# Late gate pieces issued from GpSimd's queue, and the last product, update and store in two sets of columns

**Trace summary.** How to read it: one execution, slowest core, us unless ns; L and a number is a source line. 1 busy time by engine, 2 the same in 40 slices (tenths; PEclk the granted TensorE clock), 3 DMA queues, 4 the chain that set the end, 5 groups by cost and what they waited for, 6 DMA issues and landing times.

```text
span 426.7 us, 3580 instructions; the slowest of 8 cores (421.7 to 426.7 us)
## 1 busy us (share of the span) xinstructions
PE 313.3 (73%) x1266; PEld 116.5 (27%) x1266; DVE 186.0 (44%) x451; ACT 77.7 (18%) x182; POOL 86.0 (20%) x77
## 2 busy tenths in 40 slices
PE   1769899999999995868119656776565794666875
PEld 0258666633344221223102210221011120010211
DVE  0074634222330121034459568644885354444551
ACT  1023214151341100012302210300030000000020
POOL 1030000000000000001503543434434424443100
PEclk9999999999999998789657675865556578555597
DMA  8999999999999999999999999999999999999963
GB/s 222 335 340 342 319 342 336 339 323 351 344 329 348 343 344 339 326 344 341 334 351 343 342 341 323 340 338 333 334 346 345 334 305 333 339 340 341 346 188 109
DMA packets 20452, 138.82 MB, mean 325 GB/s; under 512 B 2561, under 2 KB 3009, under 8 KB 4306
## 3 DMA queue, kind: packets, MB, share of 16 engines
q1 hardware_dynamic: 10992, 71.28, 49.8%
q0 software_dynamic: 9216, 67.11, 46.1%
q10 hardware_dynamic: 226, 0.20, 0.1%
HBM read 138.32 MB, written 0.26 MB: 325 GB/s over the span
## 4 chain that ended last, share of the span: by engine, by line
DMA 48%; PE 39%; DVE 6%; issue 4%; ACT 1%; SPq 0%; POOL 0%; DVEq 0%; ACTq 0%; POOLq 0%
DMA uv<-in_experts,idx 37%; PE PS L413 10%; PE PS L389 7%; DMA raw<-in_o 7%; PE PS L720 4%; PE PS L482 4%; DMA raw<-in_mod 3%; DMA raw<-in_gt 2%; PE PS L600 2%; PE PS L599 2%; PE PS L460 1%; PE PS L440 1%; PE PS L641 1%; DVE wkv L299 1%; PE PS L530 1%
## 5 line engine op out<-in xcount | busy, mean ns | idle before, releaser
L720 PE MATMUL PS<-uv,diag 128*64 128x512 f32 x256 | 104.3, 914 | 76.9 <-DVE diag L1241 76.8
L371 POOL DMA_INDIRECT uv<-in_experts,idx x64 | 80.5, 1257 | 262.3 <-DVE idx L1144 147.9
L1234 DVE SCALAR_TENSOR_TENSOR uv<-uv,h2n 128x1024 f32<-128x1024 f32 x64 | 78.5, 1227 | 80.9 <-DMA uv<-in_experts,idx 80.5
L720 PEld LDWEIGHTS PS<-uv,diag 128*64 128x64 f32 x256 | 17.7, 180 | 154.1 <-DVE diag L1241 133.0
L919 ACT ACTIVATE dots<-dots 128x1 f32<-128x1 f32 x64 | 12.9, 202 | 170.8 <-DVE uv L1234 170.6
L389 PE MATMUL PS<-raw,silu_c 128*32 128x512 f32 x160 | 23.5, 691 | 14.3 <-DMA raw<-in_mod 14.3
L1241 DVE TENSOR_SCALAR diag<-stacked_i,dots,gate_w 128x64 f32<-128x64 f32 x64 | 20.0, 312 | 3.2 <-ACT dots L919 3.2
L482 PE MATMUL PS<-wkv,xT_all 128*128 128x192 f32 x96 | 18.4, 351 | 3.2 <-DVE wkv L299 3.2
L389 PE MATMUL PS<-raw,h2T 128*64 128x512 f32 x64 | 18.7, 735 | 0.8 <-ACTq L762 0.8
L482 PEld LDWEIGHTS PS<-wkv,xT_all 128*128 128x128 f32 x96 | 17.0, 206 | 6.5 <-DMA xT_all<-in_xT_all 4.8
L413 PE MATMUL PS<-raw,hT 128*64 128x512 f32 x72 | 16.5, 598 | 0.0
(11 more groups left out here) (249 smaller groups left out, 342.5 us busy)
## 6 DMA issues: line engine op xcount, KB each, us to landing
raw<-in_mod SPq DMA_DIRECT2D x20, 1024.0 KB, 21.3
raw<-in_pq SPq DMA_DIRECT2D x8, 1024.0 KB, 34.7
raw<-in_ga SPq DMA_DIRECT2D x4, 1024.0 KB, 23.8
xT_all<-in_xT_all SPq DMA_DIRECT2D x3, 1024.0 KB, 29.9
raw<-in_v SPq DMA_DIRECT2D x3, 1024.0 KB, 18.8
raw<-in_u SPq DMA_DIRECT2D x3, 1024.0 KB, 17.6
raw<-in_pa SPq DMA_DIRECT2D x3, 1024.0 KB, 21.4
raw<-in_o SPq DMA_DIRECT2D x3, 1024.0 KB, 27.5
```

The source lines that it names most:

```text
L371: nc.gpsimd.indirect_dma_start(out=uv[:, n % N_UV, :], out_offset=None, in_=inp["experts"], in_offset=bass.IndirectOffsetOnAxis(ap=idx[:, ...
L720: last = nc.tensor.matmul(half_rows(h, 6), diag[:, n % 8, :], uv[:, n % N_UV, D + h * CH:D + (h + 1) * CH], start=n == 0, stop=n == SLOTS - 1)
L1234: nc.vector.scalar_tensor_tensor(out=u, in0=u, scalar=1.0, in1=h2n[:, :], op0=ALU.mult, op1=ALU.mult, accum_out=dots[:, n:n + 1]).then_inc ...
```

**Old kernel.**

| | us |
|---|---|
| time, median of 3 runs | 428.88 (428.81 to 430.53) |
| the profiled execution, time | 428.64 |
| its span on the slowest core, 4 | 426.7 |
| spans of the 8 cores | 421.7 to 426.7 |
| TensorE busy | 313.3 (73%) |
| VectorE busy | 186.0 (44%) |
| GpSimd busy | 86.0 (20%) |
| ScalarE busy | 77.7 (18%) |
| moved by DMA | 138.82 MB, mean 325 GB/s |

**Computes.**

```python
hx2 = modulate(rms_norm(x, g_pre2), sh2x, sc2x)
x = x + gt2x * rms_norm(peer(hx2, w_pq, k1, k2, u_exp, v_exp), g_post2)

# gt2x: the sixth part of silu(c) @ w_mod + b_mod, one row of 1024 for all tokens
# peer, per token and head: the 16 best of 16 x 16 pairs of keys give 16 expert numbers idx, then
act = gelu(einsum('thkd,td->thk', u_exp[idx], xb))
return einsum('thk,thkd->td', gw * act, v_exp[idx])
```

**Modification.**

1. The third piece of the gate stays 1 MB and the fourth 512 KB; the fifth is cut in two (256 KB each), the last k tile's first and second set of 256 columns of each half. The host lays the last k tile out to suit.
2. The four late pieces are issued by GpSimd behind the last gather, not by SyncE. Each has a semaphore of its own. The wait for gather 62 is gone; each still waits for its place in the ring.
3. The gate's sum stands in two PSUM banks, 256 columns in each (`gate`), so all its matmuls have 256 columns instead of 512. `y_sums` comes ahead of all late pieces.
4. VectorE multiplies and adds the first set of columns when its last piece has been used, then the second. Each set is stored on its own, on both queues.
5. The filler matmuls come behind product 63 as well.

```diff
-UNREAD = range(SLOTS - 7, SLOTS - 1)
+UNREAD = range(SLOTS - 7, SLOTS)
...
-late = [("gt2", h) for h in range(2, 5)]
+late = [("gt2", h) for h in range(2, 6)]
+GATE_COLS = {0: (0, 2 * D), 1: (0, 2 * D), 2: (0, 2 * D), 3: (0, D), 4: (D, D + CH), 5: (D + CH, 2 * D)}
...
         @block.sync
-                if (c, h) == late[0]:
-
-                    sp.wait_ge(uv_in[(SLOTS - 2) % N_UV], 16 * ((SLOTS - 2) // N_UV + 1))
+                if (c, h) in late:
+                    break
...
-            sp.wait_ge(sem("out_done"), 1)
-            sp.dma_start(out[:, 0:CH], y_out[0:OWN, :]).then_inc(sem("stored"), 16)
-            sp.wait_ge(sem("stored"), 16)
+            for n in range(2):
+                sp.wait_ge(sem("out_done"), n + 1)
+                sp.dma_start(out[:, n * COL:(n + 1) * COL], y_out[0:OWN, n * COL:(n + 1) * COL]).then_inc(sem("stored"), 16)
+            sp.wait_ge(sem("stored"), 32)
...
         @block.gpsimd
+            for c, h in late:
+                i = PIECE_AT[c, h]
+                a, b = GATE_COLS[h]
+                pool.wait_ge(piece_used, BEFORE[i] + 1)
+                pool.dma_start(loaded(c, h)[:, 0:b - a], inp[c][min(h, 3)][:, a:b]).then_inc(sem(f"gate_in{h}"), 16)
...
         @block.tensor
+            def gate(q):
+                if q == 0:
+                    stack_free("gt2")
+                    stack_taken(pe, "pq3")
+                    for n in range(2):
+                        for h in range(2):
+                            nc.tensor.matmul(gate_half(h, n), ident[0:ROWS, ROW_OF["gt2"] + h:ROW_OF["gt2"] + h + 1].to_broadcast([ROWS, OWN]), rows_in[0:ROWS, n * COL:(n + 1) * COL], start=True, stop=False)
+                piece_loaded(pe, "gt2", q)
+                for k in (range(2 * q, 2 * q + 2) if q < 3 else (6,) if q == 3 else (7,)):
+                    for n in range(2) if q < 4 else (q - 4,):
+                        for h in range(2):
+                            at = k % 2 * D + h * CH + n * COL if q < 4 else h * COL
+                            last = nc.tensor.matmul(gate_half(h, n), silu_c[:, k, 0:1].to_broadcast([P, OWN]), loaded("gt2", q)[:, at:at + COL], start=False, stop=k == KD - 1)
+                last.then_inc(piece_used, 1)
...
-            wide("gt2", range(2, 5), silu_c, between=y_sums)
+            y_sums()
+            for q in range(2, 6):
+                gate(q)
...
         @block.vector
-            proj_done(dve, "gt2")
-            chain(nc.vector.tensor_tensor(z[:, :], stack_bank("gt2"), z[:, :], ALU.mult))
-            nc.vector.scalar_tensor_tensor(out=y_out[:, :], in0=z[:, :], scalar=st(S_YR), in1=x1_nat[:, :], op0=ALU.mult, op1=ALU.add).then_inc(sem("out_done"), 1)
+            for n in range(2):
+                mine = slice(n * COL, (n + 1) * COL)
+                dve.wait_ge(piece_used, PIECE_AT["gt2", 4 + n] + 1)
+                chain(nc.vector.tensor_tensor(z[:, mine], gate_bank(n), z[:, mine], ALU.mult))
+                nc.vector.scalar_tensor_tensor(out=y_out[:, mine], in0=z[:, mine], scalar=st(S_YR), in1=x1_nat[:, mine], op0=ALU.mult, op1=ALU.add).then_inc(sem("out_done"), 1)
```

More of the change, by code:

```diff
@@ L54 @@
 COLS = 32
+GATE_SIGNALS = 16
+COL = CH // 2
 PRODUCT_AT = {2: 2, 16: 3}
@@ L273, in piece_loaded @@
             i = PIECE_AT[c, h]
-            eng.wait_ge(w_in[SLOT_OF[i]], 16 * LOAD_OF[i])
+            if (c, h) in late:
+                eng.wait_ge(sem(f"gate_in{h}"), GATE_SIGNALS)
+            else:
+                eng.wait_ge(w_in[SLOT_OF[i]], 16 * LOAD_OF[i])
         def loaded(c, h):
@@ L301, in layer @@
         half_rows = lambda h, b: PS[h * OWN:(h + 1) * OWN, b, :]
+        gate_bank = lambda n: bank((PROJ.index("gt2") + n) % 2)[:, 0:COL]
+        gate_half = lambda h, n: gate_bank(n)[h * OWN:(h + 1) * OWN, :]
         folded = lambda ap: ap.rearrange("p (n h t) -> p h n t", n=4, h=2)
@@ L398, in proj, with wide @@
                 half(c, 1, tokens, OWN)
-            def wide(c, quarters, tokens, between=None):
+            def wide(c, quarters, tokens):
                 b = PROJ.index(c) % 2
@@ L405, in wide @@
                         stack_free(c)
-                        if c in ROW_OF:
-                            spread_rows(c, b, stop=False)
                     piece_loaded(pe, c, q)
                     w = loaded(c, q).rearrange("p (k n) -> p k n", k=2)
-                    ks = range(2 * q, 2 * q + 2) if c != "gt2" or q < 3 else [q + 3]
+                    ks = range(2 * q, 2 * q + 2)
                     for k in ks:
                         for h in range(2):
-                            last = nc.tensor.matmul(half_rows(h, b), tokens[:, k, 0:OWN] if c != "gt2" else tokens[:, k, 0:1].to_broadcast([P, OWN]), w[:, k - ks[0], h * CH:(h + 1) * CH], start=k == 0 and c not in ROW_OF, stop=k == KD - 1)
-                        if between and k == 2 * quarters[0]:
-                            between()
+                            last = nc.tensor.matmul(half_rows(h, b), tokens[:, k, 0:OWN], w[:, k - ks[0], h * CH:(h + 1) * CH], start=k == 0, stop=k == KD - 1)
                     last.then_inc(piece_used, 1)
+            def gate(q):
[12 more added lines that the diff above has]
+                last.then_inc(piece_used, 1)
             def mod(c, between=None):
@@ L715, in _ @@
                     spread("g_post2")
-                    wide("gt2", (0, 1), silu_c)
+                    gate(0)
+                    gate(1)
                 pe.wait_ge(sem("diag_set"), n + 1)
@@ L929, in _ @@
             root(st(S_YR), PS[:, 4, 0:1], D, "y_root")
-            act.wait_ge(sem("out_done"), 1)
-            act.dma_start(out[:, CH:D], y_out[OWN:P, :]).then_inc(sem("stored_act"), 16)
-            act.wait_ge(sem("stored_act"), 16)
+            for n in range(2):
+                act.wait_ge(sem("out_done"), n + 1)
+                act.dma_start(out[:, CH + n * COL:CH + (n + 1) * COL], y_out[OWN:P, n * COL:(n + 1) * COL]).then_inc(sem("stored_act"), 16)
+            act.wait_ge(sem("stored_act"), 32)
         @block.vector
```

5 lines of the change are left out of this document (3 added, 2 removed).

**Predicted.** Middle bound by bytes, so only the end, with late gate and low clock, can change. Core 4: gather 63 412.1, sums 416.1, TensorE 419.55, VectorE 421.15, store 424.3; 428.64 - 2.4 = 426.2 us (own range 425.2 to 427.2, cases 425.0 to 429.2).

**After the run.** About level: a run takes 0.35% less time than it did.

| | before | changed |
|---|---|---|
| time, median of 22 runs each, us | 428.39 | 427.34 |
| ratio to before, 95% interval | | 0.9965 (0.9949 to 0.9981) |
| the profiled execution, us | 428.64 | 427.36 |
| span of its slowest core, us | 426.7 (core 4) | 425.6 (core 4) |
| spans of the 8 cores, us | 421.7 to 426.7 | 422.4 to 425.6 |

The changed kernel is faster by 0.35%, or 1.5 us, where the medians in the table, taken over all runs, differ by 1.05. Each run's time is that of its slowest core.

The account below looks back on a forecast made before the run.

Parts of the forecast that it names:

- Issue: Four plain DMAs behind gather 63 on GpSimd: 5 to 8 us, issued by 401 to 404, before engines run dry; cost nothing.
- Transfers: Gate pieces queue behind the gathers, fill the hole from 407; first lands about 415.1, last about 418.2.
- not in order: Rival, chance 0.06: engines serve pieces beside the gathers; gather 63 up to 6.1 us late, time 431.7.
- Gather 63's delay: Straggling engine shares memory with the gate pieces: 0 to 1.0 us, taken as 0.6; gather 63 at 412.1.
- the sign that the prediction named: Sign of being right: gather 63's dot within 1 us of the time before, relative to gather 60.
- The square, the sums and the gate's matmuls: After gather 63: square read 3.7 us later, sums done 416.1, four k tiles 3.44 us, TensorE ends 419.55.
- The split and the store: At the end: split brings nothing where TensorE bounds; VectorE ends 421.15; store 3.1 us, at best 0.2 less.
- Which core counts: Core 4 sets the time and stays last: 424.3 after the change, nearest other core, 5, at 423.5.
- The filler: Added behind product 63 on TensorE: 0.86 us, done before the square, fills idle time; no gain priced.
- the low clock: Rival, chance 0.22: a late core's TensorE still falls to 1.2 GHz in the gate, costing 1.7 to 3.4 us: 427.9 to 429.6.
- The rule on the issuing engine: Skill sends simple loads to SyncE; by it alone 0.4 us worse with cold starts; pieces queued behind gathers pay no start.
- The row of slices: Profile row read as 330 to 350 GB/s from the first gather until the last two slices: the middle is byte-bound.

Follow-up runs that it names:

- the doubled filler: Changed kernel with gate(2) ahead of the sums replacing the filler behind product 63, and filler behind products 61 and 62 doubled: 0.9963; repeated, 0.9982.
- the whole columns: Changed kernel with VectorE's last two steps and the stores taking all columns at once, all matmuls kept: 1.0029 (0.9972 to 1.0085).

**Why the forecast came out as it did.**

The direction was right. But 427.34 is 1.1 us above the forecast of 426.2; it lies inside the range over all cases (425.0 to 429.2), which the rivals had widened, and above the forecast's own (425.2 to 427.2) and above 426.7, the line for "faster". The gain forecast was 2.4 us and the measured one is 1.5. On core 4 the forecast span was 424.3 and the measured one 425.6. Of these 1.3 us, gather 63's transit makes 1.2, the later issue 0.6, and the tail, 0.5 shorter than forecast, takes 0.5 back: two misses in part cancel. Point by point:

- **Issue: right.** Four plain DMAs took 2.22 us of GpSimd (about 0.58 each), not 5 to 8, and were out by 398.7. The cover was more than enough.
- **Transfers: right.** The pieces ran behind the gathers, the hole is gone, and no core of the changed kernel's two profiles waited for a piece behind the sums. The margin is small: where TensorE wanted the first piece about 1 us sooner, in the run with GpSimd's queue alone, three of eight cores waited for it, and once, in the second profile with the doubled filler, it came 3.9 us after gather 63's dot, where the changed kernel starts the gate. The rival "not in order" fell. What it priced (gather 63 late by microseconds) is what the other queue does, as the run with SyncE after gather 61 shows.
- **Gather 63's delay: mis-sized.** Taken at 0.6, bounds 0 to 1.0. Measured 0.7 to 0.9 on the mean of the cores, inside the bounds, but the transit of core 4 is 1.8 longer (18.63 against 16.84). Counted from gather 60's dot, the sign that the prediction named, gather 63 came 0.6 us later in the mean (9.51 against 8.88) and 1.5 on core 4 (9.58 against 8.08), more than the 1 us allowed. On core 4 the wide gap, 4.03 us, stands ahead of gather 62, and 63 follows 2.42 behind; how much of it the pieces caused isn't shown. A core tends to be the slowest because its gather 63 is late, so the time can see more of this term than its mean.
- **The square, the sums and the gate's matmuls: right.** 3.68 us from dot to the read of the sum, 3.65 for 32 records of 256 columns, at full clock on all eight cores. What the sum didn't weigh is that the sums ahead of the late pieces hold the gate back by 0.7 to 1 us where the first piece is there.
- **The split and the store: mis-sized.** Said to bring nothing, at best 0.2; measured 0.65. I had the store's fixed part at 3.1 us whatever its size; with half the bytes it was 0.5 less. That term alone makes the forecast of the tail 12.2 in place of 11.66.
- **Which core counts: too much hung on one.** I took core 4, with a tail of 15.2, as what the change shortens. Cores 1 and 6, which waited least for the gate, had 12.3 and 12.5, so there the tail gains 0.7 to 0.8, the price of gather 63 takes all of it back, and the gain exists only on the late or slow cores. Core 4 lost 3.5 us of tail, gave back 1.8 in transit, and gather 63 was issued 0.6 later: 1.1 us, from 426.7 to 425.6.
- **The filler: priced wrong.** I gave it no effect of its own and put the low clock at 0.22 as a rival. The run without it falls back to 1.0003. So the gain hangs on it: with GpSimd's queue and without the filler nothing is left; with the filler and SyncE's queue (0.9969 and 0.9979) about all is there. Alone it isn't shown to be enough (0.9983, 0.9949 to 1.0018).
- **The rule on the issuing engine.** The Trainium skill, "DMA: Bandwidth & Descriptors", Issuing engine by pattern, sends a simple load to SyncE. The trace agrees in so far as the old queue was level in time and 0.4 us ahead from issue to end. The row that shows why is gather 63's, 2.46 us behind 62: SyncE's pieces came too late to delay it. What the first byte costs on either queue no row here separates.
- **Readings and sums.** The row of slices runs from 305 to 351 GB/s from the first gather on, not 330 to 350; that data flowed only from about 411 is in rows 6 (159 GB/s in the last slice), not rows 4; four fifths of 0.54 and a third of 0.14 make 0.48, not 0.49. Nothing in the forecast hangs on these.

What is left open: why the queue alone has a shorter stretch from issue to end and no better time, and how the measured 1.5 us divides exactly, since the parts (filler, split, order of the sums) weren't each taken away on one chip. Open too is what decides whether a given core's clock falls: long gaps ahead of gather 63 and waits for the gate make it likelier in these profiles, and neither tells the cores apart in every case.

**What to carry to other kernels.**

Where a long queue of transfers ends in one straggling engine, the bytes placed behind it fill the hole for the others but slow the straggler; put them in the same queue, or in a second one only when one gather is still out (2.46 us, no cost) and not when two are (4.94 us); and price the last gather's delay on the core where it lands last. Before crediting an earlier load, look at the granted clock of each core in the stretch that uses it: one idle gap ahead of a short matmul phase can cost more than the wait for the data. Last stores of half the size finish sooner, even where the arithmetic ahead of them gains nothing.

**What the runs showed of the hardware that I had not expected.**

- 0.86 us of unread matmuls kept the clock through the following 3.65 us on most cores: with them none of the 16 cores in the changed kernel's two profiles fell, and 2 of 8 in that of the whole columns, without them 4 of 8.
- A plain DMA of 256 KB to 1 MB took GpSimd 0.58 to 0.60 us to issue, an indirect one of 1 MB 1.2 to 1.3 (median before, mean after).
- The same 2.1 MB cost the last gather 0.7 to 0.9 us when queued behind it on its own queue and 2.5 us when another queue issued them on the landing of gather 61.
- A store of 64 KB landed 0.5 us sooner than one of 128 KB (median 2.1 against 2.6).
